# Decay, root and scan of the last RG-LRU unit moved in between the first attention steps

### What does this kernel compute?

```python
def rg_lru_group(xr, gr, conv_w, conv_b, wa, ba, wx, bx, lam):
    xc = causal_dwconv(xr, conv_w, conv_b)
    ...
    r = jax.nn.sigmoid(...)                    # from xc and wa
    i = jax.nn.sigmoid(...)                    # from xc and wx
    log_a = RG_C * r * jax.nn.log_sigmoid(lam)
    a = jnp.exp(log_a)                         # "decay"
    mult = jnp.sqrt(-jnp.expm1(2.0 * log_a))   # "root"
    bterm = mult * (i * xc)
    _, h = lax.associative_scan(combine, (a, bterm), axis=1)   # "scan"
    return h * jax.nn.gelu(gr)

def chunk_attention_group(q, k, v, rel_bias):  # chunks of 64 frames, 8 chunks back
    ...
    p = jax.nn.softmax(s, axis=-1)
    return jnp.einsum('bnhqk,bnkhd->bnqhd', p, vb)
...
y = jnp.concatenate([y_rnn, y_att], axis=-1) @ w_out[l]
x = x + g1[:, None, :] * y
...                                            # norm, up projection, ConvFFN, down projection
```

### What does the change do?

Decay and root of units 0 to 6 stay where they are. Decay of unit 7 moves on ScalarE to behind the exp of attention step 1, and its root to behind the exp of step 4; its scan moves on VectorE from ahead of the first attention step to behind the projection copy in step 7. The two `yt` buffers move to the memory of two buffers of the recurrent group that are free earlier, and the waits of `denom` and of the copies into `yt` follow: they no longer wait for the products of all units (`rg_y`), but for `rg_input` of unit 6 and of unit 7.

```diff
--- before.py
+++ after.py
@@ -263,7 +263,7 @@
     stage = [alloc("stage%d" % i, [128, 8, 512], F32, at=a) for i, a in enumerate((XRP, HY, HY + 16384, QS + 16384, VT))]
     pbuf = [alloc("pbuf%d" % i, [128, 2, 512], BF16, at=PB + 2048 * i) for i in range(4)]
     lr = [alloc("lr%d" % i, [128, 512], F32, at=PB + 8192 + 2048 * i) for i in range(2)]
-    yt = [alloc("yt%d" % i, [128, 512], F32, at=TMP + 22016 + 2048 * i) for i in range(2)]
+    yt = [alloc("yt%d" % i, [128, 512], F32, at=a) for i, a in enumerate((TMP + 24576, PB + 12288))]
 
 
     h2 = alloc("h2", [128, 8, 2048], BF16, at=QS)
@@ -907,8 +907,9 @@
                 conv(CONV_AT[i])
             if i - 1 in GATE_AT:
                 gate_tanh(GATE_AT[i - 1])
-                decay(GATE_AT[i - 1])
-                root(GATE_AT[i - 1])
+                if i < VA0 - 3:
+                    decay(GATE_AT[i - 1])
+                    root(GATE_AT[i - 1])
 
         def square(q, src):
             if q >= 4:
@@ -930,7 +931,7 @@
         def denom(g):
 
             if g == 0:
-                e.wait_ge("rg_y", 8)
+                e.wait_ge("rg_dve", 4 * 6 + 1)
             elif g >= 2:
                 e.wait_ge("at_y", g - 1)
             h.activation(lr[g % 2][0:64, :], psum[64:128, YB * 512:YB * 512 + 512], AF.Ln).then_inc(sem["at_ln"], 1)
@@ -943,6 +944,11 @@
                 if k >= 4:
                     e.wait_ge("at_o", k - 3)
                 h.activation(pbuf[k % 4][:, :, 0:n], psv[:, sb:sb + 2, 0:n], AF.Exp).then_inc(sem["at_p"], 1)
+
+            if k == 1:
+                decay(7)
+            elif k == 4:
+                root(7)
             if k - 2 in LAST:
                 e.wait_ge("at_o", k - 1)
                 denom(LAST[k - 2])
@@ -1156,7 +1162,6 @@
                     rg_scan(GATE_AT[i - 5])
             if i - 1 in MOD_AT:
                 mod_piece(MOD_AT[i - 1])
-        rg_scan(7)
 
         e.wait_ge("mod_dve", 12)
         h.scalar_tensor_tensor(p_gm2, sc2, 1.0, p_n2g, ALU.add, ALU.mult).then_inc(sem["gm2"], 1)
@@ -1191,8 +1196,8 @@
             if k - 2 in LAST:
                 g = LAST[k - 2]
                 e.wait_ge("at_o", k - 1)
-                if g == 0:
-                    e.wait_ge("rg_y", 8)
+                if g == 1:
+                    e.wait_ge("rg_dve", 4 * 7 + 1)
                 if g >= 2:
                     e.wait_ge("at_y", g - 1)
                 h.tensor_copy(yt[g % 2][0:64, :], psum[0:64, YB * 512:YB * 512 + 512]).then_inc(sem["at_yc"], 1)
@@ -1206,6 +1211,8 @@
                 h.tensor_tensor(hy[:, 4 + g % 4, cols(g // 4)], yt[g % 2][:], lr[g % 2][:], ALU.mult).then_inc(sem["at_y"], 1)
             if k < 2 * (80 - VA0) and k % 2 == 1:
                 ip_tile(VA0 + k // 2)
+                if k == 7:
+                    rg_scan(7)
             if k in H2_MUL:
                 h2_item(H2_MUL[k])
             if k in H2_SUM:
```

### Where does the old version spend its time?

How to read it: one execution, slowest core, us unless ns; L and a number is a source line. 1 busy time by engine, 2 the same in 40 slices (tenths; PEclk the granted TensorE clock), 3 DMA queues, 4 the chain that set the end, 5 groups by cost and what they waited for, 6 DMA issues and landing times.

```text
span 847.9 us, 12298 instructions; the slowest of 8 cores (842.9 to 847.9 us)
## 1 busy us (share of the span) xinstructions
PE 772.7 (91%) x4188; PEld 367.7 (43%) x4262; DVE 535.2 (63%) x640; ACT 421.3 (50%) x507; POOL 274.3 (32%) x231
## 2 busy tenths in 40 slices
PE   1268999997999999879999999999999999999996
PEld 0133444543444443334444444444444444444585
DVE  2667898656534487868777777777777732116444
ACT  3358469878677777457545454544545420001021
POOL 0001004322014454412344444435353436444400
PEclk9999999999999999989999999999999999999998
DMA  8999727854251103387222222222222059003523
GB/s 243 342 318 191 118 50 129 143 108 119 51 199 51 50 2 121 129 206 235 40 43 41 39 38 38 38 37 38 38 38 38 12 93 212 1 0 100 199 100 100
DMA packets 29964, 86.70 MB, mean 102 GB/s; under 512 B 4304, under 2 KB 6736, under 8 KB 24656
## 3 DMA queue, kind: packets, MB, share of 16 engines
q0 software_dynamic: 9936, 32.28, 23.2%
q1 hardware_dynamic: 19968, 53.64, 19.0%
HBM read 101.40 MB, written 16.78 MB: 139 GB/s over the span
## 4 chain that ended last, share of the span: by engine, by line
PE 75%; ACT 7%; DMA 6%; issue 5%; DVE 4%; SPq 1%; POOL 0%; DVEq 0%; ACTq 0%; POOLq 0%
PE psum L749 34%; PE psum L769 18%; PE psum L583 11%; DMA stage<-win_p 4%; ACT pbuf L945 3%; PE psum L674 3%; PE psum L586 2%; DMA wring<-ada_p 2%; PE psum L660 2%; PE psum L639 2%; PE psum L642 1%; SPq L341 1%; ACT h L961 1%; ACT lr L937 1%; DVE ntmp L1179 1%
## 5 line engine op out<-in xcount | busy, mean ns | idle before, releaser
L749 PE MATMUL psum<-h,uring 128*128 128x512 bf16 x1380 | 303.2, 379 | 4.0 <-ACT h L961 1.6
L749 PEld LDWEIGHTS psum<-h,uring 128*128 128x128 bf16 x1408 | 137.5, 98 | 169.6 <-issue 4.6
L769 PE MATMUL psum<-gbuf,wd 128*128 128x512 bf16 (+1 forms) x870 | 154.0, 336 | 0.9 <-DVE x2b L1247 0.4
L583 PE MATMUL psum<-hy,wring 128*128 128x512 bf16 x498 | 117.1, 389 | 8.1 <-ACT hy L823 6.8
L769 PEld LDWEIGHTS psum<-gbuf,wd 128*128 128x128 bf16 x880 | 86.0, 98 | 67.2 <-issue 0.8
L480 POOL TENSOR_TENSOR gbuf<-cg,cv 128x1024 bf16<-128x1024 f32 x44 | 103.9, 2365 | 29.6 <-DVE cv L1234 29.3
L994 ACT ACTIVATE cg<-psum,prm 128x1024 f32<-128x1024 f32 x44 | 53.0, 1204 | 91.7 <-PE psum L749 87.3
L945 ACT ACTIVATE pbuf<-psum 128x1024 bf16<-128x1024 f32 (+3 forms) x112 | 77.3, 703 | 38.6 <-PE psum L642 27.2
L1247 DVE SCALAR_TENSOR_TENSOR x2b<-psum,prm,x2b 128x512 f32<-128x512 f32 (+1 forms) x40 | 25.4, 642 | 100.3 <-PE psum L769 100.3
L994 ACT ACTIVATE cv<-psum,prm 128x1024 f32<-128x1024 f32 x44 | 53.0, 1204 | 56.2 <-PE psum L749 53.5
L583 PEld LDWEIGHTS psum<-hy,wring 128*128 128x128 bf16 x512 | 50.3, 99 | 70.5 <-issue 15.6
(11 more groups left out here) (113 smaller groups left out, 848.4 us busy)
## 6 DMA issues: line engine op xcount, KB each, us to landing
uring<-wup_p POOLq DMA_DIRECT2D x44, 256.0 KB, 3.7
xn<-x_p SPq DMA_DIRECT2D x8, 1024.0 KB, 10.1
stage<-ada_p SPq DMA_DIRECT2D x8, 1024.0 KB, 24.2
wring<-ada_p POOLq DMA_DIRECT2D x8, 1024.0 KB, 10.6
xb<-x_p SPq DMA_DIRECT2D x8, 1024.0 KB, 10.0
x2d<-xb SPq DMA_DIRECT2D x8, 1024.0 KB, 7.5
x2b<-x2d SPq DMA_DIRECT2D x8, 1024.0 KB, 9.7
outT<-x2b SPq DMA_DIRECT2D x24, 256.0 KB, 3.0
```

What stands on the lines that cost most here:

```text
L583: mm = h.matmul(bank(ip_bank(i)), w[:, kc, mc * 128:(mc + 1) * 128], hy[:, kc, cols(t)], start=kc == 0, stop=kc == 7)
L749: mm = h.matmul(bank(b), uring[n % NU][:, kc, :], h2[:, kc, cols(t)], start=kc == 0, stop=kc == 7)
L769: mm = h.matmul(bank(d % 4, TOK[t][1]), wd[m][:, kc, :], gbuf[kc][:, tok(t)], start=kc == 0, stop=kc == NFC - 1)
```

### How fast was the old version?

| | before |
|---|---|
| time, median of 3 runs (lowest to highest) | 849.3 us (848.94 to 849.34) |
| time of the profiled execution | 849.47 us |
| its span (slowest core; all cores 842.9 to 847.9) | 847.9 us |
| TensorE matmul busy (share of the span) | 772.7 us (91%) |
| VectorE busy | 535.2 us (63%) |
| ScalarE busy | 421.3 us (50%) |
| GpSimd busy | 274.3 us (32%) |
| chain that ended last, shares | PE 75%, ACT 7%, DMA 6%, issue 5%, DVE 4% |
| mean granted TensorE clock, share of full speed | 0.989 on core 0, 0.989 to 0.991 on all |

### Did it help?

Change in run time: +0.34%.

The changed kernel takes 852.1 us against 849.3 us: the ratio is 1.0034, 95% interval 1.0022 to 1.0045. It is slower by 2.8 us; the forecast was 0.7 us faster, and its range ended at 850.2 us. Executions in which one die ran at a much lower granted clock, as the one of 874.1 us among the eight here, are left out of all ratios.

What follows compares the result with a forecast made beforehand. TensorE was taken as nearly full behind two short waits at the start of attention, so net gains there reach the end. Of 2.35 us removed, 1.65 return and 0.7 stay: 848.6 us, range 847.4 to 850.2.

Steps and rivals of the forecast that it cites:

- The step of the first waits: Start of attention: TensorE's waits of 1.57 us (scores of step 2) and 0.78 us (half tile of step 4) go, together 2.35 us.
- The step of what root gives back: Root with two table loads (3.67 us) between exps of steps 4 and 5 delays step 7's scores; 1.65 us given back.
- The step of the scan: VectorE behind the copy of step 7: scan with product and carry takes 3.8 us; next copies have just enough room.
- The strongest way to the other side: Exp of step 4 no earlier, scan holding second-list copies: root costs 1.3 us, copies about another; 851.5 us. Slower by over 0.2%: 0.11.

### Why was the prediction wrong?

The forecast was 848.6 us, 0.7 us less than before; measured were 852.1 us, 2.8 us more.

**The main cause.** Two things make the loss, and with both taken away in the changed kernel the time is 0.9992 of the kernel before (95% interval 0.9982 to 1.0002). A list below is the attention steps of one head pair, and ScalarE's root of unit 7 is the square root that the change moved behind the exp of step 4. One is that VectorE's product for the first attention list, which now stands right behind the moved scan, runs into GpSimd's product of unit 7, which the same scan releases: 2.55 us instead of 0.68, and 1.7 us of new waits on TensorE, whose value matmuls of the third list need VectorE's copies for the second. The other is TensorE's half clock in the first attention steps, which some cores had before too, but which was hidden there under the wait for the first exps; the change took that wait away and laid the half clock open. Together with a second fall behind the new waits, the half clock is the larger part on the cores that set the time: in the profiled execution of the changed kernel cores with a full clock take 645.6 us from their first scores to the end against 645.0 before, and the cores with two stretches of half clock 648.3 to 650.2. Each remedy alone brought back only a part: with GpSimd's product held until VectorE's was done the ratio was 1.0024 (1.0014 to 1.0033) instead of 1.0034 (1.0022 to 1.0045), with idle matmuls in the wait before the first scores 1.0021 (1.0009 to 1.0033). These intervals overlap with that of the changed kernel; that of both remedies together lies below all three.

**The step of the first waits: right.** The forecast said that the waits of 1.57 us for the exp and 0.78 us for the projection copy would go, and that decay would fit into the slack. Both waits are gone. The forecast had the exps of steps 4 and 5 end at 211.0 and 215.5 us, and on the slowest core they ended at 211.27 and 215.77, but that is luck: this core reached attention 1.5 us earlier than the core that the forecast was read from, and then lost about as much at half clock. Counted from the first scores, the forecast had the exp of step 4 end after 8.1 us; it was 8.3 us on the cores with a full clock and 9.8 on the slowest core. Two readings of the second wait were off. Of its 0.78 us, 0.22 is a matmul that is missing from the trace of that core: it shows three of the half tile's four matmuls, and the six cores that show all four waited 0.56 or 0.57 us. And it was not the scan alone that held the projection copy, but also the operation behind it, shown below.

**The step of what root gives back: right in mechanism and nearly in size, on cores with a full clock.** Some 1.65 us of the two removed waits were to be given back before the scores of step 7, which wait for the exp behind root, and 0.7 to stay. These scores now wait 1.76 us for it. They come 12.90 us after the first scores on the cores with a full clock, against 13.43 before: 0.53 us stay there. With GpSimd's product held back these cores ended 0.3 us ahead of before (644.6 against 645.0), which is within the spread of the cores. On the other cores they come 14.4 to 15.5 us later, so the gain is already lost by step 7.

**The step of the scan: wrong.** The scan with its product and carry was to take 3.8 us behind the copy of step 7, "where the next copies have just enough room". The 3.8 us were nearly right (3.9, with 1.22, 2.35 and 0.15 and the gaps), and the room was as small as said. But between the scan and these copies stands VectorE's product for the first list, and the forecast had no term for what the scan does to it: it left this at nothing. It went from 0.68 to 2.55 us, because GpSimd's product, released by the scan's end, began 0.13 us ahead of it. With GpSimd's product held until after it, and the scan left where it is, VectorE's product took 0.69 us and the value matmuls of the third list no longer waited. Before the change the same thing was there to be read, on VectorE and on GpSimd behind the scan of unit 7, and in the chain of work that ended last:

```profile
209.12 2.10 DVE L1162 SCALAR_TENSOR_TENSOR prm<-prm 128x8 f32<-128x8 f32 x1
```

```profile
209.06 2.14 POOL L436 TENSOR_TENSOR gg<-gg,t_C 128x1024 bf16<-128x1024 bf16 x1 [8.16 <-DVE t_C L1095]
```

```profile
209.12 2.11 DVE prm L1162
211.39 0.70 DVE vt L1072
212.44 0.81 PE psum L586 x3
```

An operation on 8 columns took 2.10 us there, and takes 0.15 after the change, where no GpSimd product runs beside it. Behind it stood the projection copy that the half tile of step 4 waited for. An estimate from these rows: at 0.15 us the copy would have come 1.95 us earlier, and the wait of 0.56 us would not have been there with the scan where it was. So this wait, too, came from GpSimd's product; the change freed that copy and put another operation in its place, with the copies for the second list behind it. Holding back the product in the kernel before was not tried.

The Trainium skill, "SBUF — State Buffer", section "Who interferes with whom", says that a VectorE instruction with both inputs in SBUF contends with a GpSimd instruction that reads SBUF, and that the one that issues second is blocked until the first is through. The traces agree: 2.55 and 2.10 us beside GpSimd's 2.14, and 0.69 when the order is turned.

**What the forecast left out: the clock.** Its sum had no term for the clock: every matmul counted at the full clock, since the slowest core's rows of before showed it so. Two other cores of that profile ran the first steps at half clock (four matmuls 1.77 us instead of 1.03) and lost nothing: 644.4 and 644.5 us to the end, as against 644.8 to 645.5. On them the wait of 1.57 us for the exp was simply absent. So this wait was not all gain to be had; on some cores it was the cushion. After the change the same slow steps cost about 1.5 us by step 7 (14.4 us from the first scores instead of 12.9), on one core 2.6 (15.5). On the same cores the clock fell a second time, behind the wait before step 7 or the waits for the second list's copies, and the median core with a low clock ended 3.1 us behind the median core with a full one (648.7 against 645.6). With GpSimd's product held back the median low core took 646.4, so some 2.3 us hung on that product, by the waits and by the second fall behind them, and most of the rest on the first fall. As eight cores run and the slowest counts, the time goes by these. Filling the wait of 3.2 us before the first scores kept the clock at 1.00 through the first 30 us of attention on all eight cores of the changed kernel, and did nothing for the kernel before (1.0007, interval 0.9997 to 1.0017).

The Trainium skill, "TensorE: Matmul & The Clock Gate", section "What's actually happening", says that this clock has two levels, 1.2 and 2.4 GHz, and goes by how busy the engine has been lately. The granted clocks here, 0.50 and 1.00, agree with the two levels.

**The strongest way to the other side** was named with 851.5 us, for a late exp of step 4 and a scan that holds the copies of the second list. The copies were indeed held, but by GpSimd and not by the scan's length. The exp of step 4 began 9.15 us after the first scores before the change, and after it earlier on seven cores (7.2 to 8.8) and later on one (9.9, at half clock). That the size came near the measured 852.1 us is luck: the clock is not in it.

**What stays open.** Why three of eight cores kept the full clock behind the same waits was not tried. The gain that was forecast is not shown either: with both causes taken away the interval of the ratio still holds 1.

### What carries over to other kernels?

When an operation moves, look at what its end releases on the other engines, and what then runs beside the next operation on its own engine; an odd duration in the trace before (2.10 us for 8 columns) tells of such a neighbour. Look at the granted clock on every core and not only on the slowest: a wait that the sum wants to remove may be the one that hides slow matmuls elsewhere. A gain that is read from one engine's waits holds only for the cores that have those waits.

### What was not expected of the hardware?

Idle matmuls in one wait of 3.2 us also kept the clock up behind later waits of 1.8 and 1.7 us, which were unchanged: in the profiled executions five of eight cores fell twice without them, and none with them. VectorE's copies out of PSUM did not suffer from GpSimd's product: one took 0.69 us at 198.82 us, while GpSimd's product of unit 6 ran from 198.77 for 2.12 us.
